# Output products later in each slot of a mixer step, and the diagonal matrices of D built in mid-step

**Profile.** How to read it: one execution, slowest core, us unless ns; L and a number is a source line. 1 busy time by engine, 2 the same in 40 slices (tenths; PEclk the granted TensorE clock), 3 DMA queues, 4 the chain that set the end, 5 groups by cost and what they waited for, 6 DMA issues and landing times.

```text
span 3307.9 us, 49206 instructions; the slowest of 8 cores (3275.3 to 3307.9 us)
## 1 busy us (share of the span) xinstructions
PE 2336.7 (71%) x14378; PEld 1250.8 (38%) x14378; DVE 1454.1 (44%) x2435; ACT 1328.5 (40%) x2625; POOL 822.2 (25%) x1375
## 2 busy tenths in 40 slices
PE   3879898835664777666786677757835444999998
PEld 1334344423332434333443344433434332444444
DVE  0122232226775666566665666664445511222222
ACT  1122222225665565555665556655622112212211
POOL 2111221314443444424433333441200000000000
PEclk9979899967877888888888888878967656999999
DMA  7976654987443445423334232225579336111111
GB/s 131 154 112 89 109 96 71 107 140 113 82 112 74 87 109 126 125 71 115 111 98 115 80 112 86 98 104 183 172 214 251 101 134 209 46 45 64 45 36 45
DMA packets 297152, 361.43 MB, mean 109 GB/s; under 512 B 126758, under 2 KB 226094, under 8 KB 295436
## 3 DMA queue, kind: packets, MB, share of 16 engines
q1 hardware_dynamic: 140108, 293.73, 27.9%
q0 software_dynamic: 156784, 64.56, 18.8%
HBM read 368.34 MB, written 101.19 MB: 142 GB/s over the span
## 4 chain that ended last, share of the span: by engine, by line
PE 52%; DVE 14%; DMA 13%; issue 8%; POOL 6%; ACT 5%; SPq 1%; DVEq 1%; another core or an unknown queue 1%; POOLq 0%; ACTq 0%
PE bank L403 9%; PE bank L406 9%; PE bank L450 9%; PE bank L430 6%; PE bank L601 3%; DVE arena L1319 3%; DMA arena<-sss 2%; DVE arena L1363 2%; PE bank L580 2%; PE bank L615 2%; PE bank L593 2%; PE bank L587 2%; DMA arena<-xp 1%; DMA arena<-wu 1%; DMA arena<-xms 1%
## 5 line engine op out<-in xcount | busy, mean ns | idle before, releaser
L1319 DVE SCALAR_TENSOR_TENSOR arena<-arena 128x512 f32<-128x512 f32 (+1 forms) x600 | 462.2, 770 | 289.1 <-ACT arena L938 220.4
L450 PE MATMUL bank<-arena 128*128 128x512 bf16 (+1 forms) x1920 | 448.5, 384 | 104.8 <-DMA arena<-xms 82.0
L403 PE MATMUL bank<-arena 128*128 128x512 bf16 x1408 | 348.7, 392 | 55.2 <-ACT arena L837 22.6
L1290 DVE TENSOR_TENSOR arena<-arena,bank 128x512 bf16<-128x512 f32 x176 | 121.1, 688 | 552.3 <-PE bank L406 548.6
L430 PE MATMUL bank<-arena 128*128 128x512 bf16 (+1 forms) x1496 | 334.1, 383 | 26.0 <-DMA arena<-wd 18.3
L406 PE MATMUL bank<-arena 128*128 128x512 bf16 x1408 | 339.3, 385 | 0.0
L885 ACT ACTIVATE arena<-bank 128x512 f32<-128x512 f32 x176 | 105.1, 597 | 526.2 <-PE bank L403 526.2
L532 PE MATMUL bank<-arena 128*128 128x128 bf16 x256 | 48.6, 242 | 351.2 <-POOL arena L1786 289.7
L450 PEld LDWEIGHTS bank<-arena 128*128 128x128 bf16 x1920 | 173.4, 107 | 296.3 <-issue 178.5
L935 ACT ACTIVATE arena<-bank 128x512 f32<-128x512 f32 (+1 forms) x200 | 104.0, 520 | 437.5 <-PE bank L450 361.3
L430 PEld LDWEIGHTS bank<-arena 128*128 128x128 bf16 (+1 forms) x1496 | 145.9, 99 | 204.8 <-issue 39.4
(11 more groups left out here) (247 smaller groups left out, 4124.8 us busy)
## 6 DMA issues: line engine op xcount, KB each, us to landing
arena<-uscr SPq DMA_DIRECT2D x160, 512.0 KB, 4.1
arena<-mscr SPq DMA_DIRECT2D x80, 640.0 KB, 4.5
arena<-x SPq DMA_DIRECT2D x48, 512.0 KB, 4.4
arena<-xp SPq DMA_DIRECT2D x32, 512.0 KB, 6.6
x<-arena SPq DMA_DIRECT2D x32, 512.0 KB, 5.0
o_sss<-arena SPq DMA_DIRECT2D x16, 1024.0 KB, 6.8
uscr<-win POOLq DMA_DIRECT2D x48, 256.0 KB, 7.1
arena<-w2s SPq DMA_DIRECT2D x22, 512.0 KB, 8.9
```

The lines of the kernel that those rows point to most:

```text
L403: ins = pe.matmul(pg[:, :], F["WG"][j][:, k, o:o + 128], F["XNT"][:, k, :], start=k == 0, stop=k == 7)
L450: ins = pe.matmul(p[:, 0:t.T], slot[:, k * 256 + off:k * 256 + off + 128], X[:, k, 0:t.T], start=k == 0, stop=k == 7)
L1290: v.tensor_tensor(out=F["HT"][:, fc, :], in0=F["SG"][fc % 2], in1=BANK[2 * (fc % 2) + 1][:, :], op=ALU.mult).then_inc(*DVEd.up(("ht", ph, ...
L1319: v.scalar_tensor_tensor(out=xc[:, 0:T_], in0=wk[:, kk * sh:kk * sh + T_], scalar=PF[:, base + kk:base + kk + 1], in1=xc[:, 0:T_], op0=ALU ...
```

**Starting point.**

- median of 3 runs: 3295.77 us
- the profiled execution: 3308.91 us, span 3307.9 us
- PE (TensorE matmuls) busy: 2336.7 us, 71%
- DVE (VectorE) busy: 1454.1 us, 44%
- ACT (ScalarE) busy: 1328.5 us, 40%
- POOL (GpSimd) busy: 822.2 us, 25%
- from 1200 to 1400 us: PE, DVE, ACT, POOL busy: 146.63, 126.05, 120.11, 86.53 us
- granted TensorE clock, 1200 to 1400 us: 0.87

**Task.**

```python
x = x + 0.5 * rmsnorm(swiglu(rmsnorm(x, n1), wg, wu, wd), n2)      # FFN 1
proj = u @ w_in      # rg_x | rg_gate | z | xBC | dt | gate_rg | gate_ssd
h = rg_lru(causal_conv(rg_x));  y_rg = h * gelu(rg_gate)
xs, B, C = silu(causal_conv(xBC))
w = (C @ B.T) * exp(segment sums) * dt                # per chunk
y = w @ xs + (C @ state) * exp(acs)                   # output products
state = chunk_decay * state + B.T @ (decay * dt * xs)
y = (y + ssd_d[:, None] * xs) * silu(z)               # D skip
y_ssd = y * rsqrt(mean(y * y per group) + eps) * norm_w
m = sigmoid(g_rg) * (y_rg @ wp_rg) + sigmoid(g_ssd) * (y_ssd @ wp_ssd)
x = x + rmsnorm(m @ w_out, n4)
```

**Modification.** In each of slots 0 to 3, TensorE's output product of a chunk (`yprod(w, s)`) moves from the front of the slot to a place just ahead of the merge part, behind the projection and the other products of the slot. VectorE's reading of it (`yout(w, s)`) moves in the same way behind the convolution taps. GpSimd builds the diagonal matrices in slot 4 between `xd(v, 1)` and `stb(v, 1)`, where before they were built after `stb(v, 3)` at the end of the step. The number of instructions and their sizes do not change. ScalarE's order is as before.

```diff
 # TensorE, mixer step
-                if w is not None:
-                    yprod(w, 0)
                 if u is not None:
...
                     proj(u, "rgx", 0, 0)
                     if g == 0 and not t.sample:
                         dt_proj(t)
                 if v is not None:
                     xtr(v)
+                if w is not None:
+                    yprod(w, 0)
                 merge_slot(i, 0)
-                if w is not None:
-                    yprod(w, 1)
...
                     seg(v, 0)
+                if w is not None:
+                    yprod(w, 1)
                 merge_slot(i, 1)
...
                 if u is not None:
                     proj(u, "B", 1, 128)
                 if vp:
                     seg(v, 2)
+                if w is not None:
+                    yprod(w, 3)
                 merge_slot(i, 3)
 # VectorE, mixer step
-                if w is not None:
-                    yout(w, 0)
                 if u is not None:
                     taps(u, 0)
...
+                if w is not None:
+                    yout(w, 0)
                 merge_slot(i, 0)
                 out_slot(i, 0)
-                if w is not None:
-                    yout(w, 1)
...
                 if vp:
                     wprod(n, 2)
+                if w is not None:
+                    yout(w, 3)
                 merge_slot(i, 3)
 # GpSimd, mixer step
                 if u is not None:
                     xcb(u)
                 if vp:
                     xd(v, 1)
-                if vp:
+                    diag(v)
                     stb(v, 1)
                 merge_slot(i, 4)
...
                 if vp:
                     stb(v, 3)
-                    diag(v)
```

More of the change, by code:

```diff
@@ L656, in mixer @@
                     seg(v, 0)
+                if w is not None:
+                    yprod(w, 1)
                 merge_slot(i, 1)
-                if w is not None:
-                    yprod(w, 2)
                 if u is not None:
@@ L665, in mixer @@
                     rgates(v)
+                if w is not None:
+                    yprod(w, 2)
                 merge_slot(i, 2)
-                if w is not None:
-                    yprod(w, 3)
                 if u is not None:
@@ L1481, in mixer @@
                     wprod(n, 0)
+                if w is not None:
+                    yout(w, 1)
                 merge_slot(i, 1)
-                if w is not None:
-                    yout(w, 2)
                 if u is not None:
@@ L1490, in mixer @@
                     uu(n)
+                if w is not None:
+                    yout(w, 2)
                 merge_slot(i, 2)
                 out_slot(i, 2)
-                if w is not None:
-                    yout(w, 3)
                 if u is not None:
```

**After the run.** New time over old: 1.0342, so slower.

The kernel became slower. The median is 3457.56 us (3406.42 to 3526.54, 4 runs) against 3294.91 us before, and the ratio of the times is 1.0342, with a 95% interval of 1.0312 to 1.0372: some 3408 us, 113 us more. The range and the direction of the prediction were both missed. (The median lies above that ratio because in some executions the cores of one die ran at a lower clock; the ratios and what is worked out from them leave those executions out, and the waits and spans of single cores are from a die that ran at the higher clock.)

The account below looks back on a forecast made before the run. No engine full, a loop of waits bounds the prompt mixer's step; 7 and 2 us gained, 3 us returned, leave 6 us in some 28 of 32 steps: 3296 - 168 = 3128 us, between 3045 and 3205 us 8 times in 10.

Parts of the forecast that it names:

- TensorE waits 9 us a step for the diagonals, and this wait ends: Head of each prompt mixer step: TensorE's wait for GpSimd's diagonals, 289.7 us over 32 units, goes once the projection leads.
- ScalarE and VectorE start a step some 7 us sooner, since the projection leads: Head of the step: ScalarE's 7.15 us wait for the projection and VectorE's before its taps shrink by some 7 us.
- VectorE's waits inside the step shrink too, by perhaps 2 us: Inside the step: with TensorE ahead, VectorE waits less for evictions, by perhaps 2 us.
- Some 3 us come back in the tail, because the later last output delays GpSimd: End of the step: third slot's later output uses up most of GpSimd's 4.73 us idle time; 3 us of gain lost.
- The way to the other side that was named: Step's tail on VectorE and GpSimd stays the bound; diagonals add 3 us each, 96 us, to 3392 us; slower chance 0.04.

**Why the prediction was wrong.**

It forecast 3128 us, a gain of 168 us; the kernel took about 3408 us, 113 us more than before. The main cause: the change moved VectorE's reads of the outputs behind the taps but left ScalarE's list as it was, with the square of an output ahead of the eviction of the next projection. In each slot eviction, taps, output read, square and next eviction then follow one another, on two engines that take turns. ScalarE's wait ahead of the squares rose from 75 to 512 us. With the squares moved behind the eviction and nothing else changed, the kernel took 3258 us, 150 us less. The step has three parts, each a term of the forecast: the head (from the gelu to the first eviction), forecast 7 us shorter, became 5.7 us shorter; the slots (from the first to the fifth eviction), forecast 2 us shorter, became 8.6 us longer; the tail (from the fifth eviction to the next gelu), forecast 3 us longer, became 1.0 us longer.

- **"TensorE waits 9 us a step for the diagonals, and this wait ends": right.** 290 us in all became zero, though 111 us of waits, where 4 us had been, came later in TensorE's list, ahead of the transposes, for ScalarE's move of the transposed output. The diagonals moved alone made 3147 us, a gain of 145 us; the first product moved behind the projection on top of that gave nothing more (3153 us). Their 3 us are the smaller part: they were the last item of GpSimd's list, behind scan and state updates, and TensorE's next step began with them.
- **"ScalarE and VectorE start a step some 7 us sooner, since the projection leads": right, with 5.7 us.** ScalarE's wait for projections fell from 361 to 95 us in all. Either half of the change gives it: from gelu to first eviction, 8.2 us before, it is 2.4 us with the diagonals moved alone and 2.6 us with the products and reads late and the diagonals at the end. It was lost again behind the first eviction.
- **"VectorE's waits inside the step shrink too, by perhaps 2 us": this is the step that failed.** VectorE's waits for evictions, ahead of the taps, rose from 220 to 360 us in all, 4.4 us a step. The forecast looked at each engine's distance from TensorE and not at what ScalarE's list puts between two evictions. Before, the read came ahead of the taps, so the output was mostly there when ScalarE reached the square (44 waits in 128 squares, 127 after), and the square cost its own 0.6 us. After, it cannot start until the taps (2.46 us), the decay product (0.68 us) and the read (1.5 to 1.9 us) are done. The step grew from 46.7 to 50.6 us, where 40.7 us was forecast.
- **"Some 3 us come back in the tail, because the later last output delays GpSimd": right in mechanism, and near in size where it can be seen alone.** GpSimd does wait for the last square (9.25 us in the step looked at), and then runs root, weighted inputs, diagonals and rounding in a row. In the change as made the tail is 1.0 us longer; with the squares behind the evictions it is 3.5 us longer than before the change. With the slot 3 product, read and square put back, in a kernel whose other squares are moved, the time fell from 3258 to 3182 us, 76 us or 2.4 us a step.
- **The way to the other side that was named (the diagonals add 3 us to each tail, 3392 us) came within 16 us of the time, but by chance.** With the diagonals returned to the end of the step and the rest of the change kept, the kernel took 3442 us, some 34 us more, so on balance their new place is a gain and no part of the loss; they lengthened the tail by 1.2 us a step, not 3. Its chance of 0.04 for slower was far too low for a change of order on three engines whose fourth stays in its old order.

By parts, from the kernel before: diagonals in mid-step -145 us; products and reads later in the first three slots, with the squares out of the way, +35 us; the same in the last slot +76 us; the squares ahead of the evictions +150 us. These are differences between neighbouring kernels along one order of edits, so they add up to the total by construction (116 us; 113 us against the runs of the kernel before that stood beside the change, 3295 and not 3292 us), and they are not fixed prices: the diagonals bring 145 us in the old order and some 34 us in the new one. Nothing was tried on the cause of the 35 us.

The Trainium skill, PSUM — Partial Sum Buffer, section Engine vs sequencer instructions, states that the queues of ScalarE, VectorE and GpSimd are strict FIFO. The trace agrees: the projection that ScalarE evicts at 1212.80 us is ready at 1209.75 us, and it stays behind a square that waited 4.09 us, and GpSimd's rounding at 1229.15 us, whose input VectorE had written by 1227.00 us, stands behind the diagonals, which in turn followed a root that had waited 9.25 us.

**What to carry to other kernels.**

When an operation is moved in one engine's in-order list, look up its consumer's list and ask what stands behind that consumer there. If what stands there produces something that the moved operation now follows, the move closes a ring, and the consumer has to move along with it. A wait on the last item of a list is a wait for the whole list: the releaser's name in the profile (here 3 us of diagonals) says little about the size of what it brings along, so try moving that item alone first.

**What was not expected.**

- The wait that the profile showed at the head of each step was worth more than the named operation. Moving the 3 us of diagonals alone, from the end of GpSimd's list to mid-step, gave 145 us over 32 units, 4.5 us each, and TensorE's wait for them fell by 213 us.
- After that, moving the first product off the head of TensorE's list as well removed its last 77 us of waits for the diagonals and changed the time not measurably (0.9581 against 0.9558 of the kernel before, with intervals that overlap). TensorE only stood elsewhere: its waits ahead of the transposes, for ScalarE's move of the transposed output, rose from 4.6 to 87.2 us.
- Two waits in one loop need not hide each other. With only VectorE's reads moved behind the taps the kernel took some 3595 us (median of cores 4 to 7): TensorE's 277 us wait for the diagonals and ScalarE's 496 us wait for the reads stood in the same kernel, and the step took 56.8 us ((2516.0 - 755.3) / 31 from the scans' first and last start on core 5), 10.1 us more than before.
